# Own keys and gates of an mLSTM layer: from split weights to float32 products of the loaded weights

### What does this kernel compute?

```python
def rmsnorm(x, g):
    y = xf * lax.rsqrt(jnp.mean(xf * xf, axis=-1, keepdims=True) + EPS)
    return (y * g.astype(jnp.float32)).astype(x.dtype)
...
def mlstm_mixer(xn, state, w_in, b_gate, g_out, w_out):
    p = (xn @ w_in).astype(jnp.float32)
    q, k, v, o, gi, gf = jnp.split(p, [...], axis=-1)
    gates = soft_cap(jnp.concatenate([gi, gf], axis=-1) + b_gate.astype(jnp.float32))
    ig = gates[..., :H_A]
    lf = jax.nn.log_sigmoid(gates[..., H_A:])
    ...
    final, h = lax.scan(mlstm_chunk, state, xs)     # chunks of tokens carry C, n, m
...
# D_MODEL = 1024, H_A = 4, DK = 128, DV = 256, float32
```

### What does the change do?

The own tokens are multiplied by the norm weights on VectorE (`full`), and TensorE multiplies them in float32 with the weights as they were loaded (`raw`). GpSimd gathers the gate columns of both kinds into one stationary operand `wg`, 32 columns apart. In each quarter, own keys and gates now come ahead of the products of prior chunk 0; the root moves ahead of `square_prior(0)` and `key_copy(0)` on ScalarE; the own tokens' loads go first in each quarter and the prior tokens' last. The slots of the key weights are loaded again once own keys and gate columns have been read. Shortened, declarations left out:

```diff
@@ -389,6 +384,8 @@
                         sync.wait_ge(t0_low, N_WK)
                     elif old <= N_WK:
                         sync.wait_ge(wk_low, 2 * old)
+                        sync.wait_ge(own_mm, H)
+                        sync.wait_ge(wg_ok, old)
                     elif is_split_load(old):
                         sync.wait_ge(*has_low(old))
                     else:
@@ -401,15 +398,15 @@
 
 
             for q in range(N_WK):
-                sync.dma_start(raw[:, 0, 2 * q * P:2 * (q + 1) * P], prior_t[0][:, 2 * q * P:2 * (q + 1) * P])\
-                    .then_inc(loaded[0] if q == 0 else t0_loaded[q], 16)
+                sync.dma_start(xT[:, pair(q), :], own[:, pair(q), :]).then_inc(own_loaded[q], 16)
                 if q == 0:
                     for k, done in enumerate((loaded[1], wk0_second)):
                         cols_ = slice(k * 2 * HALF, (k + 1) * 2 * HALF)
                         sync.dma_start(raw[:, 1, cols_], w_keys[0][:, cols_]).then_inc(done, 16)
                 else:
                     sync.dma_start(raw[:, wk_load(q), :], w_keys[q]).then_inc(loaded[wk_load(q)], 16)
-                sync.dma_start(xT[:, pair(q), :], own[:, pair(q), :]).then_inc(own_loaded[q], 16)
+                sync.dma_start(raw[:, 0, 2 * q * P:2 * (q + 1) * P], prior_t[0][:, 2 * q * P:2 * (q + 1) * P])\
+                    .then_inc(loaded[0] if q == 0 else t0_loaded[q], 16)
             load(N_WK + 1)
             sync.dma_start(const[:, 0:C_GAIN], consts[:, 0:C_GAIN]).then_inc(const_loaded, 16)
             sync.dma_start(const[:, C_BIAS:N_CONST], consts[:, C_BIAS:N_CONST]).then_inc(const_loaded, 16)
@@ -451,7 +448,14 @@
         @block.gpsimd
         def _(pool):
 
+            nc.gpsimd.memset(wg[:, :, :, :], 0.0).then_inc(wg_zero, 1)
             nc.gpsimd.memset(rowc[:, :], 0.0).then_inc(rowc_zero, 1)
+            pool.wait_ge(wg_zero, 1)
+            for q in range(N_WK):
+                pool.wait_ge(loaded[wk_load(q)], 16)
+                if q == 0:
+                    pool.wait_ge(wk0_second, 16)
+                nc.gpsimd.tensor_copy(wg[:, pair(q), :, 0:H], raw_wk(q)[:, :, :, 2 * DK:HALF]).then_inc(wg_ok, 1)
             pool.wait_ge(own_mm, H)
             pool.wait_ge(gate_mm, 1)
             nc.gpsimd.memset(rows4[:, :, :], 0.0).then_inc(rows_zero, 1)
@@ -467,9 +471,6 @@
 
         @block.tensor
         def _(pe):
-            def both(x, k):
-                return x[:, k, :, :].rearrange("p a t -> p (a t)")
-
             def dense(out, m, x, ready=None):
 
                 pe.wait_ge(*is_loaded(load_of(m)))
@@ -550,15 +551,6 @@
                                             start=(k == 0 and n == 0), stop=(k == KD - 1 and n == 2))
                 ins.then_inc(used, 1)
 
-            def from_keys(out, j, cols_):
-
-                for k in range(KD):
-                    pe.matmul(out[:, 0:TOK2], wk_hi[:, k, j, cols_], both(hs, k), start=(k == 0), stop=False)
-                    ins = pe.matmul(out[:, TOK:TOK2], wk_lo[:, k, j, cols_], hs[:, k, 0, :], start=False,
-                                    stop=(k == KD - 1))
-                return ins
-
-
             pe.wait_ge(consts_ok, 1)
             for _ in range(WARM_UP):
                 pe.matmul(bank[7][:, 0:P], ones[:, :], ones[:, :], start=True, stop=True)
@@ -581,28 +573,34 @@
 
             def own_keys(q):
 
-                pe.wait_ge(x0_ok, q + 1)
-                for h in range(H):
-                    out = bank[OWN_BANK[h]]
-                    cols_ = slice((h % 2) * DK, (h % 2 + 1) * DK)
-                    for k in range(2 * q, 2 * q + 2):
-                        pe.matmul(out[:, 0:TOK2], wk_hi[:, k, h // 2, cols_], both(hs, k), start=(k == 0), stop=False)
-                        ins = pe.matmul(out[:, TOK:TOK2], wk_lo[:, k, h // 2, cols_], hs[:, k, 0, :], start=False,
-                                        stop=(k == KD - 1))
-                    if q == N_WK - 1:
-                        ins.then_inc(own_mm, 1)
+                pe.wait_ge(loaded[wk_load(q)], 16)
+                for k in range(2 * q, 2 * q + 2):
+                    pe.wait_ge(xg_ok, k + 1)
+                    if k == 1:
+                        pe.wait_ge(wk0_second, 16)
+                    for h in range(H):
+                        cols_ = slice((h % 2) * DK, (h % 2 + 1) * DK)
+                        ins = pe.matmul(bank[OWN_BANK[h]][:, 0:TOK], raw_wk(q)[:, k % 2, h // 2, cols_], full[:, k, :],
+                                        start=(k == 0), stop=(k == KD - 1))
+                        if k == KD - 1:
+                            ins.then_inc(own_mm, 1)
+
+            def gates(q):
+                pe.wait_ge(wg_ok, q + 1)
+                for k in range(2 * q, 2 * q + 2):
+                    ins = pe.matmul(bank[0][0:32 + H, 0:TOK], wg[:, k, :, :].rearrange("p j c -> p (j c)")[:, 0:32 + H],
+                                    full[:, k, :], start=(k == 0), stop=(k == KD - 1))
+                return ins
 
             for q in range(N_WK):
+                own_keys(q)
+                ins = gates(q)
+                if q == N_WK - 1:
+                    ins.then_inc(gate_mm, 1)
                 ins = first_keys(q)
-                if q == N_WK - 1:
-                    ins.then_inc(used, 1)
-                own_keys(q)
-            for j in range(2):
-                ins = from_keys(bank[j][0:H, :], j, slice(2 * DK, HALF))
-            ins.then_inc(gate_mm, 1)
+            ins.then_inc(used, 1)
             pe.wait_ge(own_summed, 1)
-            pe.wait_ge(own_added, 1)
-            pe.matmul(bank[SSQ][:, 0:TOK], ones[:, :], acc[:, :], start=True, stop=True).then_inc(ssq_mm, 1)
+            pe.matmul(bank[1][:, 0:TOK], ones[:, :], acc[:, :], start=True, stop=True).then_inc(ssq_mm, 1)
             prior_keys(1)
             for c in range(2, NPRI - 1):
                 prior_keys(c)
@@ -922,8 +920,7 @@
                     act.activation(wk_hi[:, kk, :, :], raw_wk(q)[:, k, :, :], ACT.Copy,
                                    scale=gain[:, G_MIX + kk:G_MIX + kk + 1]).then_inc(wk_high, 1)
                 act.wait_ge(own_loaded[q], 16)
-                act.activation(hs[:, pair(q), 0, :], xT[:, pair(q), :], ACT.Copy).then_inc(x0_hi, 1)
-                act.activation(full[:, pair(q), :], xT[:, pair(q), :], ACT.Square).then_inc(squared_own, 1)
+                act.activation(sq[:, pair(q), :], xT[:, pair(q), :], ACT.Square).then_inc(squared_own, 1)
 
             def square_prior(c):
                 act.wait_ge(xp_loaded[c % 2], 16 * (c // 2 + 1))
@@ -940,13 +937,15 @@
 
             def root(norm):
                 act.wait_ge(ssq_mm, norm + 1)
-                act.activation(rms[:, :], bank[SSQ][:, 0:TOK], ACT.Sqrt, bias=eps_t[:, :], scale=1.0 / D)\
+                act.activation(rms[:, :], bank[1 if norm == 0 else SSQ][:, 0:TOK], ACT.Sqrt, bias=eps_t[:, :], scale=1.0 / D)\
                     .then_inc(rms_ok, 1)
 
             act.dma_start(gain[:, :], consts[:, C_GAIN:C_BIAS]).then_inc(gain_loaded, 16)
             for q in range(N_WK):
                 first_high(q)
             upper(load_of(1))
+            act.wait_ge(consts_ok, 1)
+            root(0)
             square_prior(0)
 
             def key_copy(c):
@@ -954,15 +953,6 @@
                 act.activation(keys[:, c, 0, :], bank[key_bank(c, 0)][:, 0:HALF], ACT.Copy).then_inc(key_act, 1)
 
             key_copy(0)
-            for h in range(H):
-                act.wait_ge(own_mm, h + 1)
-                act.activation(part_b[:, h, :], halves(OWN_BANK[h])[1], ACT.Copy).then_inc(own_b, 1)
-            act.wait_ge(gate_mm, 1)
-            for j in range(2):
-                ins = act.activation(zb[:, j, :], bank[j][0:H, TOK:TOK2], ACT.Copy)
-            ins.then_inc(gate_b, 1)
-            act.wait_ge(consts_ok, 1)
-            root(0)
             upper(load_of(2))
             n_hi = load_of(3)
             square_prior(1)
@@ -1155,6 +1145,10 @@
 
             def first_low(q):
 
+                dve.wait_ge(own_loaded[q], 16)
+                for k in range(2 * q, 2 * q + 2):
+                    dve.tensor_scalar(full[:, k, :], xT[:, k, :], gain[:, G_MIX + k:G_MIX + k + 1], None, ALU.mult)\
+                        .then_inc(xg_ok, 1)
                 dve.wait_ge(t0_high, q + 1)
                 dve.tensor_tensor(lo[:, 0, pair(q), :], raw_piece(0)[:, pair(q), :], hi[:, 0, pair(q), :].bitcast(F32),
                                   ALU.subtract).then_inc(t0_low, 1)
@@ -1163,9 +1157,6 @@
                     dve.wait_ge(wk_high, kk + 1)
                     dve.scalar_tensor_tensor(wk_lo[:, kk, :, :], raw_wk(q)[:, k, :, :], gain[:, G_MIX + kk:G_MIX + kk + 1],
                                              wk_hi[:, kk, :, :].bitcast(F32), ALU.mult, ALU.subtract).then_inc(wk_low, 1)
-                dve.wait_ge(x0_hi, q + 1)
-                dve.tensor_tensor(hs[:, pair(q), 1, :], xT[:, pair(q), :], hs[:, pair(q), 0, :].bitcast(F32),
```

(34 more changed lines are left out.)

### What does the profiler show before the change?

The page is one execution under the profiler, slowest core; times in us unless marked ns, Lnnn a source line. Parts: engine busy times, 40 slices in busy tenths (PEclk is TensorE's granted clock), DMA queues, the critical chain, the costliest instruction groups (busy, mean ns, idle before and its releaser), DMA issues.

```text
span 567.8 us, 10188 instructions; the slowest of 8 cores (565.1 to 567.8 us)
## 1 busy us (share of the span) xinstructions
PE 557.5 (98%) x4391; PEld 544.7 (96%) x4391; DVE 176.2 (31%) x485; ACT 122.8 (22%) x272; POOL 4.5 (1%) x10
## 2 busy tenths in 40 slices
PE   7999999999999999999999999999999999999994
PEld 7999998889999999999999999999999999999994
DVE  3753136832226421211201123434314122121113
ACT  4666327412122120000000031321003000000001
POOL 0000000000000010000000000000000000000000
PEclk8999999999999999999999999999999999999998
DMA  8789566411231889998888788785598888888821
GB/s 217 253 287 306 175 199 205 158 42 61 87 113 38 283 246 315 289 301 280 285 264 272 268 254 253 254 249 188 188 302 257 283 266 273 266 266 274 269 91 43
DMA packets 36941, 126.61 MB, mean 223 GB/s; under 512 B 4348, under 2 KB 6524, under 8 KB 36864
## 3 DMA queue, kind: packets, MB, share of 16 engines
q1 hardware_dynamic: 36464, 125.63, 69.4%
q10 hardware_dynamic: 432, 0.33, 0.2%
HBM read 124.17 MB, written 1.77 MB: 222 GB/s over the span
## 4 chain that ended last, share of the span: by engine, by line
PE 96%; DMA 2%; DVE 1%; ACT 0%; SPq 0%; issue 0%; DVEq 0%
PE bank L479 47%; PE bank L512 24%; PE bank L696 7%; PE bank L549 6%; PE bank L718 3%; PE bank L489 2%; DMA raw<-w_keys 2%; PE bank L872 1%; PE bank L589 1%; PE bank L578 1%; PE bank L768 1%; PE bank L671 1%; PE bank L758 0%; PE bank L746 0%; PE bank L556 0%; PE bank L873 0%
## 5 line engine op out<-in xcount | busy, mean ns | idle before, releaser
L479 PE MATMUL bank<-full,raw 128*128 128x144 f32 x2144 | 268.2, 286 | 0.0
L479 PEld LDWEIGHTS bank<-full,raw 128*128 128x128 f32 x2144 | 264.4, 190 | 0.6 <-issue 0.3
L512 PE MATMUL bank<-hid,raw 128*128 128x144 f32 x704 | 86.6, 286 | 0.0
L512 PEld LDWEIGHTS bank<-hid,raw 128*128 128x128 f32 x704 | 86.4, 190 | 0.0
L1453 DVE TENSOR_TENSOR summed<-bank,rinv 128x144 f32<-128x144 f32 x44 | 13.5, 307 | 131.2 <-PE bank L479 131.1
L1098 ACT ACTIVATE sg<-summed 128x144 f32<-128x144 f32 x44 | 14.2, 323 | 148.8 <-DVE summed L1454 148.8
L1430 DVE TENSOR_TENSOR xT<-xT,bank 128x144 f32<-128x144 f32 x32 | 9.7, 304 | 104.8 <-PE bank L512 104.8
L1086 ACT ACTIVATE sq<-xT 128x144 f32<-128x144 f32 x32 | 10.3, 323 | 125.4 <-DVE xT L1430 125.4
L512 PE MATMUL bank<-gated,raw 128*128 128x144 f32 x256 | 31.6, 286 | 0.0
L512 PEld LDWEIGHTS bank<-gated,raw 128*128 128x128 f32 x256 | 31.4, 190 | 0.0
L1474 DVE TENSOR_TENSOR summed<-bank,rinv 128x144 f32<-128x144 f32 x32 | 9.6, 302 | 41.3 <-PE bank L479 41.0
(11 more groups left out here) (246 smaller groups left out, 509.3 us busy)
## 6 DMA issues: line engine op xcount, KB each, us to landing
raw<-units SPq DMA_DIRECT2D x208, 512.0 KB, 4.9
xp<-prior_x SPq DMA_DIRECT2D x7, 512.0 KB, 6.0
raw<-prior_x SPq DMA_DIRECT2D x7, 512.0 KB, 4.8
raw<-prior_t SPq DMA_DIRECT2D x6, 512.0 KB, 8.4
raw<-w_keys SPq DMA_DIRECT2D x3, 520.0 KB, 8.8
xT<-own SPq DMA_DIRECT2D x4, 144.0 KB, 8.4
raw<-w_keys SPq DMA_DIRECT2D x2, 260.0 KB, 5.5
c_smp<-state_in SPq DMA_DIRECT2D x1, 514.0 KB, 5.5
```

Of the source, the lines that this page charges most:

```text
L479: ins = pe.matmul(out, raw_piece(m)[:, k, :], x[:, k, :], start=(k == 0), stop=(k == KD - 1))
L512: ins = pe.matmul(bank[b][:, 0:TOK], raw_piece(m)[:, t % KD, :], x[:, k, :], start=(k == 0), stop=(k == nk - 1))
```

### How fast was the old version?

| | us |
|---|---|
| median of 3 runs (lowest to highest) | 569.82 (569.03 to 571.58) |
| the profiled execution, device time | 569.58 |
| its span on the slowest core | 567.8 |
| TensorE busy in it | 557.5 (98%) |
| VectorE / ScalarE / GpSimd busy | 176.2 / 122.8 / 4.5 |

### What happened to the run time?

The kernel now needs 0.75% more time.

The changed kernel took 574.42 us (median of 7 runs, 572.5 to 575.21) against 569.82 us before: a ratio of 1.0075, with a 95% interval of 1.0057 to 1.0094. The profiled execution took 574.33 us, with a span of 572.5 us on its slowest core (core 3). The ratios are taken over the undisturbed executions and are not exactly the quotients of the medians.

What follows compares the result with a forecast made beforehand. TensorE was taken to bound the kernel. The opening's gain was to be spent on the wait (chunk 1 near 27.0 us against 26.87), with about 1 us for a lower clock: 570.7 us, range 568.4 to 573.0.

Steps and rivals of the forecast that it cites:

- The arithmetic: In each quarter of the opening: own keys stay at 7.6 to 7.8 us in all, gates fall from 3.15 to 1.96 us.
- the gain in the opening: Own products without split weights fill a wait for ScalarE, about 1 us more; first keys end some 2 us earlier.
- The new wait: Between the sum of squares and chunk 1: ScalarE's root, square and copy in a row, 1.8 us, about 2.1 with hand-overs.
- The start of chunk 1: After chunk 0's keys are copied: chunk 1 starts near 27.0 us, against 26.87 before.
- the price of the clock: Behind TensorE's idle time of about 2 us: a few microseconds at half speed would add about 1 us.
- The rival: Idle ahead of chunk 1 drops the clock four or more microseconds, quarters wait for later prior tokens: 573.5 us; slower 0.14.

### Why was the prediction wrong?

Predicted were 570.7 us and no clear change, with a range up to 573.0; measured were 574.42 us, 0.75% slower.

- **The arithmetic was sized nearly rightly, the gain in the opening too low.** The prediction had own keys at 1.96 us a quarter, as much as the split products that they replace, and gates at 0.49 instead of 0.79 us. Measured were 1.96 and 0.61 us; the gates' four records come to 0.49 us at 0.122 us each, and 0.12 us went at the hand-over. Chunk 0's keys, taken as unchanged, rose from 1.48 to 1.62 us a quarter. Still the opening ended at 24.17 us, where the prediction had 24.9: the products from unsplit weights, which were to fill an early wait, gained some 2.8 us instead of 1 (an estimate, from 0.7 us at the end and 0.26 us more in each of four quarters). TensorE took up the first quarter at 5.94 us instead of 7.23, and a low clock went with the wait: the core from which the prediction was worked out had 0.80 from 5 to 13.45 us, and the changed kernel had 1.00 from 8 to 24 us on every core. The prediction read this clock as a price of the new wait, and not as a cost that the change takes away.
- **The new wait was seen, but mis-sized.** The prediction listed root, square and copy, 1.8 us of ScalarE's work between the sum and chunk 1, and about 2.1 us with hand-overs. The wait was 3.1 us. What it left out is the table load ahead of the root, 1.28 us: ScalarE had idled for 5.4 us, yet the load started only at 24.24 us, when the sum was there. With a one-element root put ahead of the wait, the wait fell to 1.8 us. The start of chunk 1 was nevertheless forecast well, 27.0 against 27.28 us, and that was luck: the opening ended 0.7 us earlier than forecast and the wait was 1.0 us longer. That this start is hardly later than before (26.87 us) also holds only against a core that had lost its clock in the opening; on the median core the start moved from 25.8 to 27.35 us.
- **The step that failed most is the price of the clock.** The prediction put it at about 1 us, "a few microseconds at half speed", from a granted clock of 0.80 over 5 us behind an earlier idle time. The next 3.45 us of the same trace have 0.80 as well, so the same reading to its end gives 0.20 x 8.45 = 1.7 us. Measured, the clock fell on seven of the eight cores, and the prior chunks' products took 37.39 us on the slowest core and 36.23 on the median one, against 34.46 us before; on cores that had a wait and kept their clock they took 34.70. So the low clock cost 2.7 us on the slowest core, where it was 0.50 from 27.3 to 33.3 us, and 1.5 on the median one; the other 0.24 us come without it. With float32 products run in the idle time they took 34.7 to 34.9 us on every core, and with the copy alone put first, the new opening left as it is, the clock stayed at 1.00 from 24 to 62 us on every core. So it is the idle time that costs this, not the new opening. The Trainium skill ("TensorE: Matmul & The Clock Gate", What's actually happening) has a gate with two rates set by how busy the array has been lately. The 0.50 and 1.00 here agree.
- **The rival came half true.** The strongest way to a slower time, 573.5 us, was a clock down for four or more microseconds and quarters that wait for the later prior tokens. The first happened on the slowest core; TensorE waited there only once in the quarters, for 0.58 us in the first.
- **A second cost of the order was not seen.** The transfer queue waits for the square: the next tokens are loaded once it is done. The root now in front of it waits for TensorE, so the queue stood still (1 GB/s moved from 24 to 27.3 us). The changed kernel hides this behind its own wait. With the copy alone put first it came out, as waits of 0.8 to 2.4 us at later chunks, and the kernel was still 0.42% slower than before. With the square put first as well these waits were gone and it was 0.24% faster than before.
- **A slow stretch on one core.** In the profiled execution one core lost 1.65 us to a second fall of the clock near 78 us, for which the prediction had no term. The time is that of the slowest of eight cores, so such a core sets it. One core each showed such a fall also with the idle time filled, with the table load early and with the square alone put first; in the profiled executions of the kernel before, of the copy alone put first and of the old order on ScalarE none did. Why it fell there was not settled.

The main cause of the measured slowdown is the new order on ScalarE: root (with its table load) and square ahead of the copy that the next chunk waits for, and the root ahead of the square that the loads wait for. With the old order put back there, and all else as changed, the ratio to the kernel before was 0.9976 (0.9963 to 0.999) instead of 1.0075: about 5.6 us by the difference of the ratios. The new arithmetic and the new order of the loads, taken together, are a small gain; they were not tried apart.

### What carries over to other kernels?

When work is moved ahead of a copy out of PSUM, or behind an operation that waits for TensorE, sum all that then stands in that engine's queue, with the table load as a row of its own, and follow every semaphore that the delayed work feeds, those of the transfer queue too. Price an idle time of TensorE not by its length alone: look in the same trace for an idle time of that length, read how slow the stretch behind it was up to its end, and look on every core whether the change takes such a stretch away as well. Test a reordering apart from the arithmetic that came with it, since here the one hid the gain of the other.

### What did the runs show of the hardware?

- A table load cost its own 1.28 us and no more: the root started 0.01 us behind it, and having it early took 1.3 us off the wait. With the copy put first, the load started 0.02 us behind the copy's end (24.03 and 24.05 us on core 3). The Trainium skill ("ScalarE: Activation LUTs", What ACT_TABLE_LOAD costs) puts a switch at about 1283 ns for the load and about 1380 ns for a drain. The first agrees; the second does not show here.
- How often the clock fell differed between like waits of TensorE ahead of chunk 1: on 2 of 8 cores behind 1.8 us, on 6 of 8 behind 2.1 us (2.7 on one of them), on 7 of 8 behind 3.1 us, and on none behind 0.4 us. With the copy put first it fell on no core, though single waits there reached 1.8 us. Two cores of one execution with the same wait and starts of 25.67 and 25.70 us took 34.70 and 36.24 us for the same products.
